# Gates, branch outputs and the mixer's output by seven half-size products each

**Profiler page.** One profiled execution on the slowest core, in us unless ns is written; L12 is line 12 of the kernel. 1 busy time (PEld: TensorE's weight loads), 2 busy tenths in 40 slices (PEclk: granted clock), 3 DMA queues, 4 the chain that ended last, 5 costly groups with the idle time before them and its releaser, 6 DMA issues.

```text
span 1121.7 us, 11660 instructions
## 1 busy us (share of the span) xinstructions
PE 1068.2 (95%) x5137; PEld 552.4 (49%) x5137; DVE 236.7 (21%) x476; ACT 97.5 (9%) x165; POOL 26.7 (2%) x25
## 2 busy tenths in 40 slices
PE   9999999999999999999989998989899999998996
PEld 7888885454545454545343434343444344242442
DVE  0082112612121211212121211212121111021214
ACT  0021100200101010101010100010000000010101
POOL 3500000000000000000000000000000000000000
PEclk9999999999999999999999999999899999999998
DMA  9953866699999999999999999999999999999993
GB/s 294 410 227 126 330 256 225 242 430 429 428 426 432 432 431 431 434 428 430 428 434 432 428 431 428 431 432 427 433 431 429 429 432 428 432 430 430 427 420 143
DMA packets 28069, 436.83 MB, mean 389 GB/s; under 512 B 3536, under 2 KB 4112, under 8 KB 6032
## 3 DMA queue, kind: packets, MB, share of 16 engines
q1 hardware_dynamic: 27616, 435.81, 92.5%
q10 hardware_dynamic: 400, 0.23, 0.1%
HBM read 434.75 MB, written 1.05 MB: 389 GB/s over the span
## 4 chain that ended last, share of the span: by engine, by line
PE 62%; DMA 36%; DVE 1%; issue 0%; ACT 0%; SPq 0%; DVEq 0%
DMA arena<-in_w_gu_dram 35%; PE bank L916 24%; PE bank L679 12%; PE bank L959 10%; PE bank L875 4%; PE wide L883 3%; PE bank L791 1%; PE bank L819 1%; PE bank L899 1%; PE bank L927 1%; PE bank L947 1%; DMA arena<-in_w_in_dram 1%; PE bank L935 0%; PE bank L667 0%; PE bank L669 0%; PE wide L710 0%
## 5 line engine op out<-in xcount | busy, mean ns | idle before, releaser
L916 PE MATMUL bank<-arena,feat 128*64 128x512 f32 x2048 | 469.6, 607 | 38.6 <-DMA arena<-in_w_gu_dram 38.4
L916 PEld LDWEIGHTS bank<-arena,feat 128*64 128x64 f32 x2048 | 203.0, 140 | 289.9 <-issue 185.7
L959 PE MATMUL bank<-arena,work 128*64 128x512 f32 x1024 | 226.8, 595 | 0.5
L959 PEld LDWEIGHTS bank<-arena,work 128*64 128x64 f32 x1024 | 70.7, 137 | 140.9 <-issue 127.9
L1316 DVE TENSOR_SCALAR work<-bank 128x512 f32<-128x512 f32 x32 | 22.1, 692 | 419.3 <-PE bank L916 419.3
L679 PE MATMUL bank<-feat,arena 128*128 128x256 f32 x448 | 98.3, 380 | 0.0
L679 PEld LDWEIGHTS bank<-feat,arena 128*128 128x128 f32 x448 | 84.6, 190 | 12.3 <-issue 1.1
L1348 DVE COPY feat<-bank 64x512 f32<-64x512 f32 x32 | 22.0, 689 | 236.7 <-PE bank L947 236.7
L605 ACT ACTIVATE bank<-work 128x512 f32<-128x512 f32 x32 | 19.2, 601 | 477.6 <-DVE work L1316 477.6
L883 PE MATMUL wide<-feat,work 128*128 128x512 f32 x128 | 59.2, 605 | 0.9 <-DVE feat L1348 0.9
L875 PEld LDWEIGHTS bank<-work,xs 128*128 128x128 f32 x480 | 54.7, 192 | 9.4 <-issue 9.4
(11 more groups left out here) (147 smaller groups left out, 389.8 us busy)
## 6 DMA issues: line engine op xcount, KB each, us to landing
arena<-in_w_gu_dram SPq DMA_DIRECT2D x44, 4096.0 KB, 44.2
arena<-in_w_down_dram SPq DMA_DIRECT2D x22, 4096.0 KB, 45.5
arena<-in_w_gu_dram SPq DMA_DIRECT2D x18, 2048.0 KB, 18.4
arena<-in_w_gu_dram SPq DMA_DIRECT2D x32, 1024.0 KB, 13.1
arena<-in_w_down_dram SPq DMA_DIRECT2D x9, 2048.0 KB, 17.2
arena<-in_w_down_dram SPq DMA_DIRECT2D x16, 1024.0 KB, 15.7
arena<-in_w_in_dram SPq DMA_DIRECT2D x14, 1024.0 KB, 21.6
arena<-in_w_gu_dram SPq DMA_DIRECT2D x4, 3072.0 KB, 45.4
```

What stands on the lines that cost most here:

```text
L916: mm = pe.matmul(ps[half * CAP:(half + 1) * CAP, :], xg[:, k, i, :], w[:, col:col + 512], start=(k == 0 and j == 3), stop=(last and j < 3))
L959: mm = pe.matmul(down_ps[part:part + CAP, :], actT[:, k % 4, k // 4, :], w[:, (k % 2) * D + half * 512:(k % 2) * D + (half + 1) * 512], st ...
```

**Old kernel.**

| what | value |
|---|---|
| median of 3 runs | 1121.19 us (1120.95 to 1122.18) |
| the profiled execution's own time / its span | 1123.48 us / 1121.7 us |
| PE, DVE, ACT, POOL busy | 95%, 21%, 9%, 2% of the span |
| DMA moved | 436.83 MB, mean 389 GB/s |
| PE busy / DMA share, 60 to 120 us | 60.0 of 60 us / 0.62, 0.40, 0.41, 0.27 in its four quarters |
| PE busy / DMA share, 195 to 210 us | 13.54 of 15 us / 0.39 |
| PE busy / DMA share, 270 to 400 us | 129.91 of 130 us / 1.01 |
| PE busy / DMA share, 700 to 1090 us | 365.44 of 390 us / 1.00 |
| DVE busy, 0 to 60 / 60 to 90 / 90 to 180 us | 7.82 / 21.69 / 19.37 us |
| granted TensorE clock, 0 to 400 us | 1.00 |
| PE waits on expert weights (L916) | 38.4 us in 20 waits |

**Reference program.**

```python
proj = x @ w_in + b_in                       # (256, 1024) @ (1024, 3840)
q, k, v, u, g_attn, g_pool = jnp.split(proj, SPLITS, axis=-1)
y_attn = sliding_window_sink_attention(q, k, v, sinks) @ w_o_attn   # 1024 -> 1024
y_pool = multiscale_pool(u, w_pool_mix, pool_scale) @ w_o_pool      # 512 -> 1024
merged = sigmoid(g_attn) * y_attn + sigmoid(g_pool) * y_pool
h = merged @ w_out                                                  # 1024 -> 1024
x = layer_norm(alpha * x + h)
h = topk_moe(x)        # top 4 of 32 experts, w_gu (32, 1024, 2048), w_down (32, 1024, 1024)
out = layer_norm(alpha * x + h)
```

**Modification.** Each of five products (gate of attention, gate of pooling, pooling output, attention output, output projection) is split into quarters: two halves of the tokens or of the inner dimension on the left (A), two halves of the inner dimension and of the columns on the right (B). It is computed by one level of Strassen's scheme: seven products of half size, each token-major with 512 columns streaming, on four sums of A (`sum_quarters`) and four sums of B (`t1` to `t4`) that VectorE makes, partly in place of weights. VectorE and ScalarE combine the products. The merged result, now token-major, is transposed by 16 TensorE transposes (`turn_m`) and copied by ScalarE to `mT` for the output projection, whose router work now lies near its end. The gates' bias is added by VectorE from a broadcast row. Transposes of probabilities, attention results and pooled mixes use the `wide` banks and lie between the seven products of the pooling gate. The order in which the SyncE queue takes rooms for expert weights is rewritten to follow the new order of release; the first input loads come in four pieces; the per-room counters of release become one counter.

```diff
+            def seven(u, between):
+                no, n, w, A = UNITS7.index(u), blocks(u), parts[u], quarter(u)
...
+                product(bank_a, A(0, 0), w["B11"], n, True).then_inc(product_done, 1)
+                between("P1")
+                pe.wait_ge(s_ready, summed + 1)
+                pe.wait_ge(t_ready[0], no + 1)
+                if no:
+                    pe.wait_ge(b_free, no)
+                product(bank_b, sum_of(u, 1), w["T1"], n, True).then_inc(product_done, 1)
+                between("P5")
...
+                pe.wait_ge(p1_taken, no + 1)
+                product(bank_a, A(0, 1), w["B21"], n, False).then_inc(product_done, 1)
...
+                product(bank_b, sum_of(u, 4), w["B22"], n, False).then_inc(product_done, 1)
...
+                product(bank_d, sum_of(u, 3), w["T3"], n, True).then_inc(product_done, 1)
...
+                product(bank_c, sum_of(u, 2), w["T2"], n, True).then_inc(product_done, 1)
...
+                product(bank_d, A(1, 1), w["T4"], n, False).then_inc(product_done, 1)
...
-            for j in range(4):
-                from_x(f"ga{j}")
...
+            seven("ga", nothing)
+            seven("gp", attention)
...
+            seven("op", nothing)
+            pe.wait_ge(wg_ready, 1)
+            seven("oa", take_merged)
...
+            product(bank_d, A(1, 1), w["T4"], 4, False, range(0, 2))
+            turn_z(0)
+            product(bank_d, A(1, 1), w["T4"], 4, False, range(2, 3))
+            logits(0)
+            product(bank_d, A(1, 1), w["T4"], 4, False, range(3, 4)).then_inc(product_done, 1)
...
             turn_z(1)
             logits(1)
+            pe.wait_ge(chosen_ready, 1)
+            pe.matmul(rank0_ps, before[:, :], chosen[:, 0, :], start=True, stop=True).then_inc(rank0_done, 1)
...
+            def turn_m(i):
+                t, b = ((0, 0), (0, 1), (1, 1), (1, 0))[i]
+                pe.wait_ge(merged, i + 1)
+                for k in range(4):
+                    mm = pe.transpose(wide[:, i, k * P:(k + 1) * P], gates[0][t][b][:, k * P:(k + 1) * P], ident[:, :])
+                mm.then_inc(m_turned, 1)
...
+                dve.tensor_tensor(w["T1"], w["B12"], w["B11"], ALU.subtract).then_inc(t_ready[0], 1)
+                dve.tensor_tensor(w["T2"], w["B22"], w["T1"], ALU.subtract).then_inc(t_ready[1], 1)
+                dve.tensor_tensor(w["T3"], w["T2"], w["B11"], ALU.subtract).then_inc(t_ready[2], 1)
+                dve.tensor_tensor(w["T4"], w["B21"], w["T2"], ALU.subtract).then_inc(t_ready[3], 1)
...
+            after("wo", "P7")
+            grow(1, 1, bank_d)
+            dve.sem_inc(y_d, 1)
+            dve.sem_inc(z_ready, 1)
             norm_scale(0)
+            moments(1, 1, xs[:, 1, halves[1]])
+            after("wo", "P4")
+            grow(1, 0, bank_d, z_ready)
+            moments(1, 0, xs[:, 1, halves[0]])
             choose(0)
+            norm_scale(1)
```

More of the change, by code:

```diff
@@ L94, in home, with product_no @@
     return STREAM[MIX.index(name) % len(STREAM)]
+def product_no(unit, product):
+    order = LASTLY if unit == "wo" else USUAL
+    return 7 * UNITS7.index(unit) + order.index(product) + 1
 def half_of(e, j):
@@ L219, in build_layer @@
         pick = work[:, 1920:2176].rearrange("p (t i j) -> p t i j", t=NT, i=2)
-        wg = work[:, 256:512].rearrange("p (k e) -> p k e", k=KD)
-        wb = work[:, 0:256].rearrange("p (k e) -> p k e", k=KD)
+        wg = gate_n[:, :, :].rearrange("p t n -> p (t n)").rearrange("p (k e) -> p k e", k=KD)
+        wb = rank_n[:, :, :].rearrange("p t n -> p (t n)")[:, 0:256].rearrange("p (k e) -> p k e", k=KD)
+        sums4 = [work[:, i * 512:(i + 1) * 512] for i in range(4)]
+        scratch = [[flat[:, (2 * t + b) * 512:(2 * t + b + 1) * 512] for b in range(2)] for t in range(2)]
         alpha_id = wrt[:, 0:4, :].rearrange("p k e -> p (k e)")
@@ L278, in build_layer @@
         gained = sem("gained")
-        wo_free = sem("wo_free")
+        gate_in = sem("gate_in")
+        s_ready = sem("s_ready")
+        t_ready = [sem(f"t{i + 1}_ready") for i in range(4)]
+        product_done = sem("product_done")
+        p1_taken = sem("p1_taken")
+        p5_taken = sem("p5_taken")
+        v_taken = sem("v_taken")
+        a_free, b_free, c_free, d_free = [sem(f"{n}_free") for n in "abcd"]
+        pre_ready = sem("pre_ready")
+        gate_ready = sem("gate_ready")
+        scratch_free = sem("scratch_free")
+        m_turned = sem("m_turned")
+        m_taken = sem("m_taken")
+        y_a, y_b, y_d = [sem(f"y_{n}") for n in "abd"]
+        wide_full = sem("wide_full")
+        wide_act = sem("wide_act")
+        wide_dve = sem("wide_dve")
         pick_first = sem("pick_first")
@@ L330, in _ @@
         def _(sp):
[L331 to L333 removed]
+            for c in range(4):
+                ks = slice(2 * c, 2 * c + 2)
+                sp.dma_start(feat[:, ks, :], x_t[:, ks, :]).then_inc(kv_in[c], 16)
                 sp.dma_start(slot("kv", k=KD)[:, ks, :], w_in[KV0 // 256, :, ks, :]).then_inc(kv_in[c], 16)
@@ L338, in wait_step, with after @@
                 sp.wait_ge(bank_full[i], before_ + 1)
+            def after(unit, product):
+                sp.wait_ge(product_done, product_no(unit, product))
+            LAST_READ = {"0": "P7", "1": "P4", "2": "P4", "3": "P6"}
             def load_mixer(name):
@@ new lines, in turned @@
+            def turned(name):
+                sp.wait_ge(wide_full, WIDE.index(name) + 1)
+            turned("pt03")
+            take_over(PROBS)
+            turned("o01")
+            take_over(PROBST)
+            turned("pt13")
+            take_over(PROBS + 1)
+            turned("o11")
+            take_over(PROBST + 1)
+            take_over(SMALL)
+            after("gp", "P6")
+            take_over(home("gp3"))
+            sp.wait_ge(pre_ready, 6)
+            sp.dma_start(ln_g, ln1_g[0].partition_broadcast(P)).then_inc(ln1_in, 16)
@@ new lines, in _ @@
+            sp.dma_start(ln_b, ln1_b[0].partition_broadcast(P)).then_inc(ln1_in, 16)
+            after("op", "P6")
+            take_over(home("op0"))
+            after("op", "P4")
+            take_over(QT)
+            take_over(home("op1"))
+            take_over(POOLED)
+            after("oa", "P7")
+            take_over(home("oa0"))
+            after("oa", "P6")
+            take_over(home("oa3"))
+            after("oa", "P4")
+            take_over(home("oa1"))
+            take_over(home("oa2"))
@@ L534, in _, with spot, keep_p1, keep_p5 @@
                 act.activation(sden[:, t, :], sden[:, t, :], ACT.Exp).then_inc(exps_ready, 1)
[L536 to L544, removed]
+            def spot(u):
+                return gates[UNITS7.index(u)] if u in ("ga", "gp") else scratch
+            def keep_p1(u):
+                act.wait_ge(product_done, product_no(u, "P1"))
+                act.activation(spot(u)[0][1], bank_a[:, :], ACT.Copy).then_inc(p1_taken, 1)
+            def keep_p5(u):
+                act.wait_ge(product_done, product_no(u, "P5"))
+                act.activation(spot(u)[1][1], bank_b[:, :], ACT.Copy).then_inc(p5_taken, 1)
+            def sigmoid(a, i):
+                act.wait_ge(pre_ready, 3 * a + i + 1)
+                g = room(GATES + a)
+                cut = (slice(0, 512), slice(D, 2 * D), slice(512, D))[i]
+                act.activation(g[:, cut], g[:, cut], ACT.Sigmoid).then_inc(gate_ready, 1)
             def turn_probs(t):
@@ L740, in attend, with mix_pooled @@
                                            start=True, stop=True)
-                    mm.then_inc(full(name), 1)
+                    mm.then_inc(wide_full, 1)
+            def mix_pooled():
+                pe.wait_ge(late_in, 3 * 16)
+                pe.wait_ge(pooled, NG)
+                for j in range(2):
+                    for i in range(2):
+                        g = 2 * j + i
+                        mm = pe.matmul(wide[:, 2 + j, i * SEQ:(i + 1) * SEQ], wmix[:, g, :], rT[g], start=True, stop=True)
+                    mm.then_inc(wide_full, 1)
@@ new lines, in nothing, with attention @@
+            def nothing(at):
+                pass
+            def attention(at):
+                if at == "P1":
+                    turn_probs(0)
+                elif at == "P5":
+                    attend(0)
+                elif at == "P2":
+                    mix_pooled()
+                elif at == "P3":
+                    turn_probs(1)
+                elif at == "P7":
+                    attend(1)
+            def turn_m(i):
[4 more added lines that the diff above has]
+                mm.then_inc(m_turned, 1)
@@ L748, in _ @@
             score(1)
-            for j in range(4):
-                from_x(f"ga{j}")
[L752 to L764, removed]
+            seven("ga", nothing)
+            seven("gp", attention)
+            pe.wait_ge(wide_dve, 10)
             pe.wait_ge(sums_ready, 2)
@@ new lines, in _ @@
+            no = UNITS7.index("wo")
+            summed = 4 * SUMS["wo"]
```

(93 more changed lines are left out.)

480 lines of the change are left out of this document (297 added, 183 removed), and 5 rows, old and new, of the table TURNS.

**Predicted.** The expert weight stream was taken to set the end, running flat out once the first expert begins, so mixer savings move the end equally: -16.6 + 1.9 + 4 + 2.7 = -8 us, giving 1113.5 us, between 1108 and 1120.

**Outcome.** New time over old: 0.9951, so close to no change.

The changed kernel takes 1117.24 us (median of 20 runs, 1114.34 to 1121.63); the kernel before took 1123.12 us in 20 runs beside it (1120.71 to 1125.68). The ratio is 0.9951, with a 95% interval of 0.9942 to 0.9960: 4.5 to 6.5 us less. The profiled execution of the changed kernel took 1115.32 us, with a span of 1113.6 us; the one before 1123.48 and 1121.7 us. So the two traces differ by 8.1 us and the medians by 5.9. The profiled execution of the changed kernel is the third fastest of its 20, so its trace shows the change at its better end; the experiments bear on what makes that difference.

What follows compares the result with a forecast made beforehand.

Steps and rivals of the forecast that it cites:

- Products and transposes: TensorE in the mixer: seven products of eight save 16.6 us over the five products; sixteen transposes give back 1.9 us.
- Stalls of 4 us: TensorE waits about 4 us before second products of pooling gate and branch outputs (banks, kept copy) and output projection's last.
- free room for the sums of weights: VectorE in the mixer: some 70 us more work, sums of 2.29 us each, much of it fitting where VectorE was idle.
- The tail: Last projection's end to first expert: 9.5 us becomes 12.2, 2.7 more, as choosing experts for the first 128 tokens lies there.
- The forecast of -8 us: Whole kernel: the sum of savings, transposes, stalls and tail, -16.6 + 1.9 + 4 + 2.7 us.

**Why the prediction was right in its sum and not in its terms.**

The main cause of the outcome is that computing each of five products by seven half-size ones shortens TensorE's run through the mixer (12.9 us less for gates, attention, branch outputs and output projection, of which 4.6 us are lost again elsewhere ahead of the first expert), and that the experts' stream of weights, which sets the end, follows the start of the first expert one to one. In the traces that start moved from 209.01 to 200.69 us and the span from 1121.7 to 1113.6; in eight profiled kernels whose starts lie between 198.9 and 209.0 us, the rest of the span took 912.3 to 913.0 us in seven and 914.4 in one. With 4.26 us of extra matmuls put in front of the first expert, and all else as changed, the ratio rose from 0.9951 to 0.9984 (0.9973 to 0.9996), where 0.9989 is what a one-to-one shift gives. The rewritten order of the preloads was still in that kernel, and behind the start the old and the new order took the same 912.7 and 912.9 us, so that order is not what pays.

What the prediction said, and what came:

- Products and transposes: 16.6 us saved, 1.9 us given back. The size was right. Both gates with the attention took 57.5 us instead of 64.7; the two branch outputs 36.8 instead of 41.5, with a fourth of the new transposes in them; the output projection 29.4 instead of 30.4, with the other transposes and a wait of 1.0 us in it. That is 12.9 us less, or 13.9 without the wait, against a forecast of 14.7.
- Stalls of 4 us, placed before the second product of the pooling gate and of the two branch outputs and before the last product of the output projection: this step failed in its place and cause. Only the last was there, with 1.0 us. The large one, 3.49 us, stood ahead of the second attention scores, where the prediction took VectorE's idle time as free room for the sums of weights. It was not: VectorE takes its work in the program's order, its product of router weights had to wait for a bias that landed at 36.2 us, then was held up by GpSimd (5.90 us instead of 0.42, and 2.33 instead of 0.41 for the next), and five sums of 2.29 us stood ahead of the softmax. VectorE got 79.7 us more to be busy with (316.4 instead of 236.7), where some 70 were forecast. In a kernel that leaves out all of GpSimd's split of the expert biases but one cast, both held-up products shrank to 0.42 and 0.41 us and the wait only to 2.82 us, as late weights held VectorE next, for 6.3 us in three waits. With the softmax moved ahead of two of the sums, the wait moved to the next step, which needed VectorE's copies, and the time was worse, 0.9967 (0.9956 to 0.9978) against 0.9951 (0.9942 to 0.9960). So it is the amount of VectorE's work in this stretch, together with GpSimd's hold-up and late data, that stalls TensorE.
- The input loads in four pieces were not in the sum. Alone on the kernel before they start the first expert 2.1 us earlier and give a ratio of 0.9981 (0.9972 to 0.9990). In the changed kernel's trace that lead is used up in the wait above, whose end VectorE sets, so there the pieces seem to bring nothing; this is read from the chain and was not run by itself. The two missed terms, -2.3 and +3.7 us by stage, come to 1.3 us together (from the unrounded times), where 3 us had been allowed for bank stalls that did not come.
- The tail, from the end of the output projection to the first expert: 2.7 us more were forecast for the serial choice of experts, 3.3 us came. 1.6 of them are the first gather of tokens, 3.57 us instead of 1.95, while the granted clock stood at 0.50 (194 to 196 us), which the forecast did not have; so the serial choice itself cost less than was forecast.

The forecast of -8 us is what the two traces show (-8.1), and that is in part luck: 0.8 us less saved than forecast, 3 us of bank stalls that did not come, 1.3 us of stall and lead that were not in the sum, and 0.6 us more in the tail nearly cancel. The medians differ by 5.9 us only, 4.5 to 6.5 by the interval. The forecast time of 1113.5 us is 3.7 us below the 1117.24 measured: about 2 us are the smaller saving, and about 2 that the kernel before took 1123.12 us in 20 runs and not the 1121.19 of the three runs at hand before.

The other piece that the prediction lacked is the granted clock behind the new waits. In the trace of the changed kernel it held at 1.00 after the wait of 3.49 us; in the two other traces that have this stretch of the program unchanged, the wait was 4.12 and 5.28 us, the clock averaged 0.66 from 60 to 70 us, and the last product of the output projection resumed at 184.24 and 185.10 us instead of 181.57. Of those 2.7 and 3.5 us, the scores and the first gate product at half clock account for 2.8 and 2.2; the rest is that VectorE let the scores begin 0.2 us earlier and 1.4 later. In a trace with TensorE's waits filled by extra matmuls the clock stayed at 1.00 in both stretches, the first expert started at 198.86 us, and the kernel took 1114.92 us (ratio 0.9931, 0.9915 to 0.9946).

So the 2 us between the trace of the changed kernel and its median may well be a clock lost in other executions: of its 20 runs, the four slowest (1118.80 to 1121.63 us) have a mean granted clock of 0.978 or 0.979 over the span, the sixteen others (1114.34 to 1118.64) 0.981 to 0.986. This is inferred, not shown: those means do not say where in the span the clock was lost, and another cause stands beside it. The kernel that leaves out GpSimd's later work took 1114.83 us (ratio 0.9931, 0.9919 to 0.9944), as little as the one with filled waits, although in its trace the clock averaged 0.83 and 0.73 in the two stretches; so VectorE being held up by GpSimd may be worth some of the 2 us too, and the runs do not divide them. Trainium skill, "TensorE: Matmul & The Clock Gate", section "What's actually happening", tells of two levels of the array's clock, 2.4 and 1.2 GHz, and of activity as what releases the upper one. The traces agree, with granted clocks of 1.00 and 0.50 and with a gather of one size that took 1.95 us at the upper and 3.62 us at the lower one.

**What to carry to other kernels.**

Where a weight stream sets the end, look for the moment from which it runs without a break, and price a change by how far it moves that moment: here 8 us of an earlier start were 8 us of span, and so it was in seven of eight kernels to within 0.7 us. An algebraic saving on TensorE is paid on the engine that makes the sums; VectorE's busy share over a stage hides that, and what counts is the order of its queue, when its data land, and whether GpSimd works beside it. A wait newly opened on TensorE should be priced above its length, as a half-clock stretch may follow it (2.2 and 2.8 us here, behind waits of 5.28 and 4.12 us). And one trace is one execution: here the trace of the changed kernel was 1.9 us faster than the median of its 20 runs, about a third of the whole gain.

**What the runs showed of the hardware.**

- In five traces VectorE's product with two operands in SBUF got through only when GpSimd's tensor operation was over: it took 5.75 to 6.01 us under a subtraction and 2.32 or 2.33 us under a cast, ending 0.3 us behind each of them, and 0.42 and 0.41 us in the kernel without them. A reduction with one operand (0.59 us) ran under the same cast unhindered. Trainium skill, "SBUF — State Buffer", section "SBUF: two separate sides", calls the shared pair of ports an exclusive lock, which a VectorE operation with two SBUF inputs and a GpSimd operation take for the whole instruction. The trace agrees, down to the one-operand reduction.
- Behind waits of 2.8 to 5.3 us TensorE's granted clock fell to 0.50 in four profiled runs and held in one. In the tail it fell with single waits of no more than 1.1 us: in the changed kernel's trace TensorE was busy 0.94 of the 2.00 us before 194 us, where the clock averaged 0.78, and from 194 to 196 us it was 0.50.
- The extra bf16 matmuls of 512 columns took 0.22 us each in a run of 19 (4.26 us), but 0.41 in the warming run at the start (4.89 us for 12), although the profile gives a granted clock of 1.00 for both.
